# Gated linear attention: the states' work moved to later steps of the next chunk, and a subtraction moved from VectorE to GpSimd

### Which function is being tuned?

```python
def gla_scan(q, k, v, log_a, S0):
    ...
    def step(S, inp):
        qx, kx, vx, ax = inp
        b = jnp.cumsum(ax, axis=1)
        diff = b[:, :, None] - b[:, None, :]
        decay = jnp.where(causal, jnp.exp(jnp.minimum(diff, 0.0)), 0.0)
        scores = jnp.einsum('bthc,bshc,btshc->btsh', qx, kx, decay)
        o = jnp.einsum('btsh,bshe->bthe', scores, vx) + jnp.einsum('bthc,bhce->bthe', qx * jnp.exp(b), S)
        b_last = b[:, -1]
        S_new = jnp.exp(b_last)[..., None] * S + jnp.einsum('bshc,bshe->bhce', kx * jnp.exp(b_last[:, None] - b), vx)
        return S_new, o
```

### Which lines change?

`behind` of the chunk before runs at steps 4 to 6 (its first part ahead of the masked copy of step 5), where it ran at steps 0 to 3. The backward output's copy comes after the new states. ScalarE copies the turned keys after the exponential of step 7, which before came after that of step 6. GpSimd does the RG-LRU's subtraction behind a chunk's seventh step.

```diff
@@ chunk_gpsimd
                     if step == 6 and v + 1 < TILES:
                         copies(v + 1)
+                    if step == NL and v < 4:
+                        pool.wait_ge(lru_high, v + 1)
+                        nc.gpsimd.tensor_tensor(AT[:, 1, v, :], ATf[:, 1, v, :], ATf[:, 0, v, :], ALU.subtract)
@@ chunk_scalar
-                    if step == 6:
+                    if step == 7:
                         keep_kT(v)
@@ chunk_vector, behind
-                if step == 0:
+                if step == 4:
                     new_state(v, 1)
-                elif step == 1:
+                elif step == 5:
                     new_state(v, 0)
                     ...
-                elif step == 2 and not o_is_first(v):
-                    add_o(v)
-                elif step == 3 and v < 4:
-                    dve.wait_ge(lru_high, v + 1)
-                    nc.vector.tensor_tensor(AT[:, 1, v, :], ATf[:, 1, v, :], ATf[:, 0, v, :], ALU.subtract)
+                    backward_out(v)
+                elif step == 6:
+                    if not o_is_first(v):
+                        add_o(v)
@@ chunk_vector, the loop
                     if step + 2 <= NL:
                         factors(v, step + 2)
-                    if step == 0 and v:
-                        backward_out(v - 1)
+                    if step == 5 and v:
+                        behind(v - 1, 4)
                     put(v, step)
-                    if v:
+                    if step in (5, 6) and v:
                         behind(v - 1, step)
                 if v + 1 < TILES:
                     first_factors(v + 1)
-            backward_out(TILES - 1)
-            for step in range(4):
+            for step in range(4, 7):
                 behind(TILES - 1, step)
```

### Where does the old version spend its time?

One profiled execution on the slowest core, in us unless ns is written; L12 is line 12 of the kernel. 1 busy time (PEld: TensorE's weight loads), 2 busy tenths in 40 slices (PEclk: granted clock), 3 DMA queues, 4 the chain that ended last, 5 costly groups with the idle time before them and its releaser, 6 DMA issues.

```text
span 3431.4 us, 44437 instructions
## 1 busy us (share of the span) xinstructions
PE 3149.4 (92%) x17132; PEld 2766.5 (81%) x17132; DVE 1819.3 (53%) x2569; ACT 1130.5 (33%) x1920; POOL 1083.0 (32%) x700
## 2 busy tenths in 40 slices
PE   6899858899889999999999899867789999999998
PEld 2788737799768999999998898556668999999997
DVE  2699669555477333333335655466676333333335
ACT  2333224555454121112113476533254121112112
POOL 1376336110024332232321221145444232323231
PEclk8999979999999999999999999956699999999999
DMA  5556535000031111011104332321131111111103
GB/s 186 175 204 209 177 104 162 33 26 1 10 108 62 50 50 49 24 49 49 49 24 117 120 126 70 129 78 42 35 108 68 43 50 49 33 40 49 49 24 123
DMA packets 182342, 270.68 MB, mean 79 GB/s; under 512 B 16392, under 2 KB 105520, under 8 KB 182192
## 3 DMA queue, kind: packets, MB, share of 16 engines
q1 hardware_dynamic: 182192, 268.65, 23.5%
HBM read 221.43 MB, written 47.19 MB: 78 GB/s over the span
## 4 chain that ended last, share of the span: by engine, by line
PE 74%; DVE 12%; issue 4%; POOL 4%; ACT 2%; DMA 1%; SPq 1%; POOLq 0%; DVEq 0%; ACTq 0%
PE psum L847 23%; PE psum L874 20%; PE psum L685 6%; PE psum L1884 4%; PE psum L688 3%; PE psum L1068 3%; PE psum L1872 2%; PE psum L1879 2%; DVE ada_acc L298 2%; PE psum L2183 2%; DVE mix_x L2380 1%; PE psum L456 1%; PE psum L3112 1%; DVE mix_v L2393 1%; PE psum L2545 1%
## 5 line engine op out<-in xcount | busy, mean ns | idle before, releaser
L847 PE MATMUL psum<-AT,WF 128*128 128x384 f32 x4608 | 805.3, 334 | 0.0
L847 PEld LDWEIGHTS psum<-AT,WF 128*128 128x128 f32 x4608 | 800.1, 188 | 2.5 <-POOL WF L2340 0.3
L874 PE MATMUL psum<-WF,H 128*128 128x512 f32 x3024 | 691.1, 389 | 0.0
L874 PEld LDWEIGHTS psum<-WF,H 128*128 128x128 f32 x3024 | 567.2, 188 | 116.9
L953 DVE TENSOR_TENSOR yacc<-yacc,psum 128x512 f32 x504 | 346.8, 688 | 331.9 <-PE psum L874 331.9
L933 DVE TENSOR_TENSOR relu_t<-relu_t 128x384 f32<-128x384 f32 x192 | 163.4, 851 | 607.7 <-ACT relu_t L893 607.7
L966 POOL TENSOR_TENSOR H<-relu_t,H 128x384 fp32r<-128x384 f32 x192 | 192.4, 1030 | 496.6 <-ACT H L897 496.6
L962 POOL TENSOR_TENSOR WF<-RAW,WF 128x2048 fp32r<-128x2048 f32 x30 | 138.9, 4631 | 504.5 <-ACT WF L888 504.5
L893 ACT ACTIVATE relu_t<-psum 128x384 f32<-128x384 f32 x192 | 94.5, 492 | 593.9 <-PE psum L847 587.8
L685 PE MATMUL psum<-WT,AT 128*128 128x512 f32 (+1 forms) x1296 | 284.2, 380 | 0.0
L685 PEld LDWEIGHTS psum<-WT,AT 128*128 128x128 f32 x1296 | 233.5, 192 | 43.6
(11 more groups left out here) (353 smaller groups left out, 4291.8 us busy)
## 6 DMA issues: line engine op xcount, KB each, us to landing
RAW<-ffn_w SPq DMA_DIRECT2D x64, 1024.0 KB, 5.9
ada_raw<-ada_w SPq DMA_DIRECT2D x18, 2048.0 KB, 8.0
RAW<-w_in_even SPq DMA_DIRECT2D x5, 2048.0 KB, 8.8
RAW<-w_in_odd SPq DMA_DIRECT2D x5, 2048.0 KB, 8.1
mix_x<-x_all SPq DMA_DIRECT2D x18, 512.0 KB, 3.3
feat_even<-stage SPq DMA_DIRECT2D x36, 256.0 KB, 4.2
x<-mix_x SPq DMA_DIRECT2D x18, 512.0 KB, 2.6
col_first<-ada_w SPq DMA_DIRECT2D x4, 2048.0 KB, 15.3
```

Source lines behind the costliest of these rows:

```text
L847: mm = nc.tensor.matmul(psum[:, bank, 0:TB], w1_part[a][:, k, m * P:(m + 1) * P], AT[:, b, k, tb * TB:(tb + 1) * TB], start=(k == 0 and n ...
L874: mm = nc.tensor.matmul(psum[:, 3 + bank, :], H1[:, slot, a, m, ds(i * TB + (u // 2) * P, P)], w2_part[b][:, m, (u % 2) * 512:(u % 2 + 1) ...
```

### What were the times without the change?

| | |
|---|---|
| time, median of 3 | 3427.88 us (3426.07 to 3429.23) |
| the profiled execution's own time | 3433.07 us |
| its span | 3431.4 us |
| PE, PEld busy | 3149.4 us (92%), 2766.5 us (81%) |
| DVE, ACT, POOL busy | 1819.3 us (53%), 1130.5 us (33%), 1083.0 us (32%) |
| the chain that ended last | PE 74%, DVE 12%, issue 4%, POOL 4%, ACT 2% |
| first and last block product (L3112) | 2248.0 and 2475.2 us |
| busy in 2404 to 2430 us, one chunk of 26 us | PE 21.58, DVE 17.05, ACT 8.71, POOL 14.40; granted clock 0.64 |

### What happened to the run time?

The edit cost 0.54% of the run time.

The changed kernel takes 3447.23 us (median of 4 runs, 3446.44 to 3448.39), against 3428.35 us before (4 runs, 3426.07 to 3429.23): a ratio of 1.0054, 95% interval 1.0041 to 1.0068. It is slower by 18.9 us, above the predicted range.

The account below looks back on a forecast made before the run. TensorE, with its waits for VectorE's masked copies, was taken to pace each GLA chunk. About +1 us per late chunk and half that per early one, about +5 us over eight, gave 3432 us, range 3417 to 3444.

Parts of the forecast that it names:

- the new chain: GpSimd's differences, exponential and factors, backward state, turn, products of steps 6 and 7: ends near 2429.5, 2.5 us later.
- The early waits: TensorE's waits for VectorE's masked copies in a chunk's first steps: to shrink by some 2 to 4 us a chunk.
- the 1.5 us given back: Products with the states and the group behind them: more at TensorE's higher rate, giving back about 1.5 us.
- the early chunks: Chunks that also lose the subtraction on VectorE: to lose about half of the late chunks' +1 us.
- The rival with the rate: Rival for the state-first run: TensorE's lower rate made the loss; turn's wait falls, time stays above 3440 us; no chance given.

### Why was the prediction wrong?

**The main cause.** The backward state was put behind step 7's factors on VectorE, and the turn of the keys (TensorE's transpose of the weighed keys, after step 5) waits for that state. TensorE waits there for 34.6 us over eight chunks, where before it did not wait, and the waits ahead of its block products shrink by only 14.3 us. With the state put ahead of those factors and all else as changed, the kernel took 3425.44 us instead of 3447.23; with this one move made in the kernel before (and the copy of the turned keys put after step 7's exponential, without which copy and state would wait for each other) it took 3447.63 us instead of 3428.16.

**Foreseen: the new chain and its length.** The forecast had the turn wait for the state behind the factors, and begin 14.7 us after the chunk's first block product (2424.4 against 2409.74). A late chunk of the kernel after (one of the last four of nine, in which neither kernel does a subtraction) shows 14.67 us (2408.11 against 2393.44), where the kernel before had 11.48. Steps 6 and 7 were to end 2.5 us later; the products with the states begin 19.29 us into the chunk, before 17.18, so 2.1 us later. That the length came out to a tenth is in part luck, as the next point shows.

**One row of it was misread.** The GpSimd row taken for the chunk's last gate difference, 0.63 us at 2421.95, belongs to step 2 of the next chunk (step 1 has no difference on GpSimd; ScalarE does it alone). Step 7's pair ended before at 2421.41, 11.7 us into the chunk, and after at 2404.82, 11.4 us. So GpSimd came 0.3 us sooner, not 1. The forecast supposed it done about 0.5 us too late, and allowed 1.4 us for exponential and factors where the rows show 1.7 from the last difference to the new state (2404.82 to 2406.54). The two misses nearly cancel.

**The early waits shrank by less than forecast.** They were to shrink by 2 to 4 us a chunk. The waits ahead of the turn fell from about 45 to 37 us in all, about 1 us a chunk; the rest of the 14.3 us are waits of steps 6 and 7, which now run straight behind the turn. The forecast rightly kept this gain out of its sum.

**The step that failed: the 1.5 us given back.** The forecast let more of the products with the states run at TensorE's higher rate, as they follow on a longer unbroken run of work. They did not. Their first four took 2.07 us, as before. The two groups behind took 1.91 and 1.26 us, in the chunk of before 1.51 and 1.03. So the stretch to the next chunk's first products grew from 4.17 to 4.76 us: 0.6 us lost instead of 1.5 gained. That makes this chunk 2.7 us longer (26.65 us from its first block products to the next chunk's; before 23.95), where the forecast left 1. Chunk by chunk, the late ones that have a next took 2.6, 3.0 and 3.2 us more. The forecast's own sum was also 1 us short: four late chunks at 1 us and four early ones at half of that make 6 us, not 5.

**The second miss: the early chunks.** The four chunks ahead of the late ones were to lose half as much, since VectorE is rid of the subtraction there. From their first block products to the next chunk's, they took 2.8, 3.1, 3.3 and 0.7 us more. In the first three, the subtraction on GpSimd stood against step 7's factors, whose first half took 2.15 us instead of 0.76, right on the new chain, and the turn waited 5.64 us instead of 3.81; the fourth has no subtraction on GpSimd. The forecast counted what VectorE saved and nothing for the two engines' meeting. With the subtraction alone moved to GpSimd, the kernel took 3432.36 us, about 4 us more than before. The Trainium skill, page "SBUF — State Buffer", section "SBUF: two separate sides", says that VectorE and GpSimd have a port pair in common, which an operation of VectorE with two inputs in SBUF and one of GpSimd that reads SBUF hold against each other for a whole instruction. The trace agrees: the factors' first half ended 0.28 us after the subtraction in the changed kernel, and 0.29 us after it where the subtraction alone was moved. That is less than the 0.43 us that such a half took in the kernel before, so these rows do not show whether the block was complete.

**The rival with the rate.** Over the chunks as a whole, the loss is not one of the clock: TensorE was busy for 182.11 us in the chunks, before for 184.25, at a granted clock of 0.62 and 0.63. In busy time, what was lost behind the turn came back in other groups: 16 block products took 1.11 us at 2396.72 in the changed kernel, and 1.97 at 2413.77 before. The turn waits for VectorE's state, and not for these products.

### What carries over to other kernels?

When work is moved to where an engine seems free, list who waits for its result, and what now stands ahead of it in that engine's order. Here a 1.42 us update went behind factors that had nothing to do with it, and TensorE waited 3.81 us for it; one place further ahead it filled an idle gap. Freeing the first steps was worth little: even with the state ahead of the factors the kernel took 3425.44 us against 3428.16, no faster than before by more than its interval.

### What did the runs show that was not expected?

A longer unbroken run of work did not bring TensorE's higher rate forward. In the late chunk of the changed kernel TensorE worked without a wait from the turn at 2408.11. It was still at the lower rate in the group of products at 2414.59 (four in 1.91 us); the change lies in the group at 2416.30 (1.26 us), 8.19 us behind the turn's start. With the state put ahead of the factors, the turn at 2387.52 waited 1.13 us instead of 3.81, and the change lies in the like group at 2395.73 (1.53 us), 8.21 us behind it. In the kernel before, the turn at 2421.22 did not wait, TensorE stood idle for 0.79 us ahead of step 7's products, and the change lies in the group at 2428.79 (1.51 us), 7.57 us behind the turn. So in these three chunks the length of the wait made little difference to when the rate changed. The products with the states, however, begin 4.62 us behind the turn now, where before they began 5.70 us behind it. They came nearer to the turn, and so a smaller part of them ran at the higher rate. What sets the moment of the change, these runs don't tell.
